# An encoder trunk on one Trainium2 core: three half tiles of the output projection ahead of the last head's first step in place of two

### Which function is being tuned?

```python
u = rmsnorm(x, norm_mix) @ w_in                  # 4 pool groups and 4 recurrent heads, columns of 128
pooled = multiscale_pool(u_pool, pool_w, pool_scale)             # 512 of the 1024 mix columns
heads  = hgrn2_mixer(u_q, u_ff, u_fb, u_i, u_g, ...)             # the other 512: two scans, forward and backward
x = x + concat([pooled, heads]) @ w_out          # the output projection
x = x + hierarchical_moe(rmsnorm(x, norm_ffn))   # top 1 of 4 groups, then top 2 of 8 experts
out = rmsnorm(x, norm_final)
```

### Which lines change?

The half tiles are handed out by a table, three in front of the first step and then 4, 4, 4, 4, 3, 2, where they were two in front and then 4, 4, 4, 4, 4, 2. All three engines that handle them follow the table. Within a step the order of the rest is kept: TensorE splits the step's first half tile around the state updates, VectorE and GpSimd take two half tiles, then the mixer output, then the others. Half tile 2 is added by VectorE behind the first step's state queries. Each step's half tiles now have numbers that are one higher, up to the fifth step.

```diff
-PARTS_PER_STEP = PARTS // NS
+PARTS_FIRST, PARTS_OF_STEP = 3, (4, 4, 4, 4, 3, 2)
+def parts_of_step(n):
+    first = PARTS_FIRST + sum(PARTS_OF_STEP[:n])
+    return range(first, first + PARTS_OF_STEP[n])
...
 # GpSimd
-                if not more:
-                    store_part(0)
-                    store_part(1)
+                for v in range(0 if more else PARTS_FIRST):
+                    store_part(v)
...
-                        store_part(PARTS_PER_STEP * n + 2)
-                        store_part(PARTS_PER_STEP * n + 3)
+                        for v in parts_of_step(n)[:2]:
+                            store_part(v)
...
-                    elif n + 1 < NS:
-                        store_part(PARTS_PER_STEP * n + 4)
-                        store_part(PARTS_PER_STEP * n + 5)
+                    else:
+                        for v in parts_of_step(n)[2:]:
+                            store_part(v)
...
 # VectorE
                     add_part(0)
                     add_part(1)
                 state_queries(h, 0)
+                for v in range(2, 2 if more else PARTS_FIRST):
+                    add_part(v)
...
-                        add_part(PARTS_PER_STEP * n + 2)
-                        add_part(PARTS_PER_STEP * n + 3)
+                        for v in parts_of_step(n)[:2]:
+                            add_part(v)
                     if d == FWD and g > 0:
                         mixer_output(h, g - 1)
-                    if not more and n + 1 < NS:
-                        add_part(PARTS_PER_STEP * n + 4)
-                        add_part(PARTS_PER_STEP * n + 5)
+                    for v in parts_of_step(n)[2:] if not more else ():
+                        add_part(v)
...
 # TensorE
                     part_of_tile(0, 2, PK)
-                    bank_for_part(1)
-                    part_of_tile(1)
+                    whole_parts(range(1, PARTS_FIRST))
...
-                    v = 2 * (2 * n + 1)
+                    v = parts_of_step(n)[0]
...
                         part_of_tile(v, 4, PK)
-                        bank_for_part(v + 1)
-                        part_of_tile(v + 1)
-                        if n + 1 < NS:
-                            first_part(2 * n + 2)
+                        whole_parts(parts_of_step(n)[1:])
                     block_outputs(h, n)
```

More of the change, by code:

```diff
@@ L46 @@
 PARTS = 2 * NT
-PARTS_PER_STEP = PARTS // NS
+PARTS_FIRST, PARTS_OF_STEP = 3, (4, 4, 4, 4, 3, 2)
+assert PARTS_FIRST + sum(PARTS_OF_STEP) == PARTS
+def parts_of_step(n):
+    first = PARTS_FIRST + sum(PARTS_OF_STEP[:n])
+    return range(first, first + PARTS_OF_STEP[n])
 N_GROUPS, PER_GROUP = 4, 8
@@ L1807, in part_of_tile, with whole_parts @@
                     last.then_inc(part_done, 1)
-            def first_part(t):
-                for v in (2 * t, 2 * t + 1):
+            def whole_parts(parts):
+                for v in parts:
                     bank_for_part(v)
```

### What does the profiler show before the change?

One profiled execution on the slowest core, in us unless ns is written; L12 is line 12 of the kernel. 1 busy time (PEld: TensorE's weight loads), 2 busy tenths in 40 slices (PEclk: granted clock), 3 DMA queues, 4 the chain that ended last, 5 costly groups with the idle time before them and its releaser, 6 DMA issues.

```text
span 1583.1 us, 32661 instructions
## 1 busy us (share of the span) xinstructions
PE 1482.8 (94%) x13888; PEld 939.9 (59%) x13888; DVE 528.8 (33%) x1113; ACT 394.1 (25%) x577; POOL 183.2 (12%) x244
## 2 busy tenths in 40 slices
PE   7999999999999997999993899999999999999990
PEld 3444445555555554455452777777777777777750
DVE  3860035535545554454458311111111111111114
ACT  4121035454445535122441100000000000000004
POOL 2011000110010010011100211111111111111110
PEclk9999999999999999999995799999999999999995
DMA  6132141132223224435582949999999999999958
GB/s 233 40 106 87 60 146 68 67 120 100 68 86 111 84 109 150 156 117 201 186 306 86 375 141 337 358 363 369 370 371 370 366 367 366 366 361 361 365 203 331
DMA packets 74688, 349.44 MB, mean 221 GB/s; under 512 B 9320, under 2 KB 22120, under 8 KB 62176
## 3 DMA queue, kind: packets, MB, share of 16 engines
q1 hardware_dynamic: 56624, 288.31, 48.6%
q0 software_dynamic: 17392, 58.18, 12.3%
q10 hardware_dynamic: 576, 1.59, 0.3%
HBM read 285.30 MB, written 62.75 MB: 220 GB/s over the span
## 4 chain that ended last, share of the span: by engine, by line
PE 52%; DVE 4%; DMA 2%; ACT 1%; issue 1%; DVEq 0%; SPq 0%; POOLq 0%; ACTq 0%
PE bank L1990 24%; PE bank L2008 14%; PE bank L1803 7%; PE bank L1876 2%; PE bank L1963 2%; DMA wup<-w 1%; PE bank L1894 1%; PE bank L1888 1%; ACT junk L1087 1%; PE bank L1746 0%; PE bank L2023 0%; DMA x_dram<-mid,sidx 0%; DVE early L1546 0%; PE bank L1755 0%; DMA wup<-x_dram 0%
## 5 line engine op out<-in xcount | busy, mean ns | idle before, releaser
L1654 PE MATMUL bank<-wide,mid 128*128 128x512 f32 x960 | 422.2, 594 | 0.9 <-issue 0.9
L1990 PEld LDWEIGHTS bank<-xgT,wup 128*64 128x64 f32 (+1 forms) x7680 | 385.9, 141 | 28.3 <-issue 19.8
L1990 PE MATMUL bank<-xgT,wup 128*64 128x96 f32 (+4 forms) x7680 | 393.2, 256 | 4.3 <-issue 2.9
L1654 PEld LDWEIGHTS bank<-wide,mid 128*128 128x128 f32 x960 | 179.4, 190 | 213.4 <-issue 212.7
L2008 PE MATMUL bank<-wide,hidT 128*128 128x512 f32 x512 | 225.6, 593 | 1.3 <-DVE mid L1587 1.3
L2008 PEld LDWEIGHTS bank<-wide,hidT 128*128 128x128 f32 x512 | 94.8, 190 | 109.2 <-issue 107.1
L1578 DVE TENSOR_TENSOR hidT<-sil,bank 128x512 f32<-128x512 f32 x30 | 20.6, 688 | 336.7 <-PE bank L1990 267.5
L1803 PE MATMUL bank<-early,mid 128*128 128x512 f32 x288 | 127.9, 598 | 2.3 <-issue 2.3
L1587 DVE TENSOR_SCALAR mid<-bank,gate_of 128x512 f32<-128x512 f32 x64 | 48.1, 751 | 191.7 <-PE bank L2008 191.6
L1070 ACT ACTIVATE sil<-bank 128x512 f32<-128x512 f32 x30 | 17.9, 597 | 374.0 <-PE bank L1990 374.0
L814 POOL DMA_INDIRECT x_dram<-mid,sidx x32 | 48.6, 1519 | 525.0 <-DVE gidx L1564 474.3
(11 more groups left out here) (256 smaller groups left out, 1263.3 us busy)
## 6 DMA issues: line engine op xcount, KB each, us to landing
wup<-w SPq DMA_DIRECT2D x64, 2048.0 KB, 16.9
wide<-w SPq DMA_DIRECT2D x32, 2048.0 KB, 10.5
u_dram<-ustage POOLq DMA_DIRECT2D x60, 256.0 KB, 2.3
rin<-u_dram SPq DMA_DIRECT2D x60, 256.0 KB, 4.5
mid<-w_in SPq DMA_DIRECT2D x23, 512.0 KB, 3.8
wide<-x_t SPq DMA_DIRECT2D x12, 512.0 KB, 11.6
mix_dram<-mixst POOLq DMA_DIRECT2D x24, 256.0 KB, 2.7
mid<-x_all SPq DMA_DIRECT2D x12, 512.0 KB, 5.5
```

What stands on the lines that cost most here:

```text
L1654: last = pe.matmul(PROJ[u % 3][:, :], wsec[:, slot, k, :], nT[:, k, g * GT:(g + 1) * GT], start=(k == 0), stop=(k == KT - 1))
L1990: last = pe.matmul(target[c0:c0 + wide_tile, at:at + rows], weights[:, s, k, f * P + c0:f * P + c0 + wide_tile], xgT[:, k, 0:rows], start= ...
```

### How long did it take before?

| | before |
|---|---|
| median of 3 runs | 1588.82 us (1584.62 to 1589.04) |
| the profiled execution | 1584.85 us, span 1583.1 us |
| granted clock of TensorE, mean | 0.968 |
| TensorE (PE) busy | 1482.8 us, 94% |
| VectorE (DVE) busy | 528.8 us, 33% |
| ScalarE (ACT) busy | 394.1 us, 25% |
| GpSimd (POOL) busy | 183.2 us, 12% |
| the half tiles' matmuls (L1803) | 288 rows, 127.9 us |
| last head's steps | about 600 to 766 us from the span's start |

### Did it help?

The edit hardly moved the run time (-0.48%).

| | before | after |
|---|---|---|
| median of 6 runs | 1586.87 us (1584.62 to 1589.04) | 1579.65 us (1577.58 to 1580.59) |
| the profiled execution, its span | 1584.85 us, 1583.1 us | 1580.59 us, 1578.8 us |
| granted clock of TensorE, mean | 0.968 | 0.973 |

The ratio is 0.9952, with a 95% interval of 0.9942 to 0.9963: 7.2 us less by the medians, 5.9 to 9.2 us by the interval.

A forecast was written before the change was run, and what follows sets the result against it. TensorE was taken to set the time, gapless except for the 5.95 us wait. The moved half tile (5.2 us) plus the clock (2.6 us) gave 7.8 us less, 1588.8 to 1581 us, range 1575.5 to 1586.5.

The forecast's parts named there:

- What bounds the kernel here: Last head's steps: TensorE runs without a gap except 5.95 us before the first step, ended only by its keys.
- The moved half tile: 12 matmuls go from the busy fifth step into the wait before the first step: 5.2 us less.
- The clock: First step, up to its long projection run: full clock instead of 0.62 after the shorter wait, 2.6 us less.
- The remaining idle time: Before the first step, 0.75 us of TensorE's 5.95 us wait is left once the half tile fills it.
- the chain to the keys: Before the first step: ScalarE and VectorE work from the previous head's last output, not needing the half tiles.
- The loads: Each step's next tile is requested about 12 us in, needed about 18.5 us in, with 4.5 us to landing.
- the way to a slower kernel: Next-tile load lands some 3 us late in each of first four steps: 12 us lost, about 1593 us, chance 0.04.
- VectorE's one more addition: VectorE adds one more half tile ahead of the second step's keys, which are needed over 15 us later.
- The remaining stages shift with it: Stages behind the last head's last step follow it as before and move earlier with it.

### Why was the prediction right, and where a term was not seen?

The kernel takes 7.2 us less (ratio 0.9952, interval 0.9942 to 0.9963), 1579.65 us where 1581 was forecast. The main cause is that a half tile of matmuls, 5.15 us of TensorE, moved from the busy fifth step into 5.95 us in which TensorE waited for the last head's first keys, of which 0.58 us are left; the second cause is that TensorE no longer leaves that wait at a low clock, worth 2.5 us. Two errors partly cancel in the 1581: the forecast started from 1588.8 us, the median of three runs, where six runs gave 1586.87, and its gain of 7.8 us was 0.6 us larger than the measured one.

- **What bounds the kernel here, right.** The forecast was that TensorE follows on without a gap through the head's six steps except for that one wait, and that only the keys end it. After the change the wait is 0.58 us, the steps still have no other gap, and the 5.15 us taken from the fifth step brought the next stage's first matmul as much closer to the first step. With a fourth half tile in front the kernel took 1579.39 us, the same within the runs' spread, and its first step began 23.19 us behind the head's first half tile, where it had begun 17.35 us behind it before: the wait has room for one, and whatever goes in beyond that delays the first step.
- **The moved half tile, right, 5.2 us forecast and 5.15 us measured.** The fifth step went from 25.90 to 20.75 us. That it is the filled wait, and not the shorter fifth step, was shown by giving the fifth step's half tile to the first step instead: 1586.75 us, ratio to before 1.0004 (0.9995 to 1.0014). With the third one in front taken from the first step, the trace shows the same stretch as with the change (135.3 us from the first transposes to the next stage, 142.99 before).
- **The clock, right, 2.6 us forecast and 2.5 us measured.** Behind the 5.95 us wait the first step's matmuls took 7.42 us at a granted clock of 0.62; behind 0.58 us of waiting they took 4.91 us at 1.00. A kernel that only computes one half tile twice to fill the wait, with no work moved, took 1584.47 us, ratio 0.9981 (0.9972 to 0.9991): 2.8 us less with more matmuls. By the Trainium skill, "TensorE: Matmul & The Clock Gate", section "Part 1: The HAM clock gate", the clock is either 1.2 or 2.4 GHz and "activity releases the throttle"; by that rule a mean of 0.62 is a stretch that was mostly at 1.2 GHz. The trace agrees: the first four transposes took 1.12 us in place of 0.60 in the second step, and the last eight matmuls of the stretch 1.05 us in both.
- **The remaining idle time, close, with one link of the chain not seen.** 0.75 us was forecast and 0.58 us came, although the keys were themselves 1.47 us later in the profiled execution, counted from the head's first half tile. That was missed, and it is not the work of the change: the head's first four matmuls took 2.58 us in place of 1.96, the mean square's two 1.91 in place of 1.02, and the keys wait for that mean square of the previous head's output. From its last matmul to the last of the keys it is 14.5 us in both kernels (608.27 to 622.75 us before, 608.89 to 623.36 after). The slow rows made TensorE's own half tiles later too, so that the rest of the wait hardly changed; with one half tile computed twice, where those rows ran at the full clock, 0.79 us were left. The kernel that took the half tile from the first step shows the slow rows as well (2.55 and 1.91 us), the other three do not, and one of these has four half tiles in front. The forecast told the chain to the keys as work of ScalarE and VectorE; these matmuls of TensorE are in it too, and the sum had no term for their clock.
- **The loads, right.** The load of the next tile into the same buffer, and with it the way to a slower kernel, cost nothing. It was issued at 635.61 us, 12.2 us into the first step (about 12 forecast), and TensorE has no gap at the half tile that needs it. VectorE's one more addition ahead of the second step's keys cost nothing either: these keys were written by 634.98 us, over 13 us before TensorE read them at 648.54. With the first step one half tile shorter still, the second step also followed without a gap.
- **"The remaining stages shift with it", right by the medians, not exactly in the profiled pair.** There the stages behind the recurrence took 820.05 us after and 817.3 before. The four other kernels had 818.8 (one half tile computed twice), 818.9 (the fifth step's half tile in the first step), 820.3 (the third in front taken from the first step) and 821.6 us (four in front) in one execution each; the three smallest have two half tiles in front, or two and the redundant one. The difference is not made where the last step hands over: up to the experts' first matmuls it is 118.51 us before and 118.53 after. It arises behind them, in the experts and the final norm, and what makes it stays open. The medians show no give-back: from the head's first half tile to the next stage the profiled executions had won 6.2 us with the change, and 2.5, 0.4, 6.2 and 7.0 us in the four others, in the order above; by the medians it is 7.2, 2.8, 0.6, 6.1 and 7.9 us. A give-back of about 1 us would be within the intervals.

### What carries over to other kernels?

A wait of the bounding engine is worth filling with work that is ready and that it must do anyway, from wherever its queue is full; here the gain was the smaller of the wait and the work, and it hardly mattered which of two busy steps gave the work. If the wait is long enough that TensorE comes out of it at a low clock, count the matmuls behind it at both clocks too: here that was a third of the gain, and it came even from work that was done twice. Look at how much of the wait is left before a second piece is moved.

### What did the runs show of the hardware?

Behind a wait of a little over 2 us the clock came out both ways. Ahead of the head's first half tile TensorE was idle for 2.14 to 2.40 us in all six profiled kernels. In four of them the matmuls behind it (four of the half tile, then the mean square's two) ran at a granted clock of 1.00 and the stretch from the first of them to where the half tile goes on took 2.65 us; in the other two, after idle times of 2.22 and 2.21 us, the clock was 0.65 and the stretch took 4.08 and 4.05 us. The longest of the six idle times, 2.40 us, was followed by the full clock, and so was another of 2.21 us, so the length of the wait alone did not decide it. By the Trainium skill, "TensorE: Matmul & The Clock Gate", section "Part 1: The HAM clock gate", the number of slow matmuls at a kernel's start is "run-variable". These traces agree in kind, in the middle of a kernel: the same six matmul rows behind nearly the same wait took 1.4 us more or less, in six kernels with one profiled execution each. Waits of 0.54 to 1.39 us straight ahead of the first step or of the fourth half tile were followed by a clock of 1.00 in all four kernels that had one. Behind waits of 5.94 and 5.95 us the first step's stretch had 0.65 and 0.62.

The low clock also came behind another wait, in all six kernels: in the stage behind the recurrence TensorE waited 2.58 to 3.52 us for a load of `mid`, and the four matmul rows behind it took 2.60 to 3.78 us at a granted clock of 0.50 to 0.74, where four such rows took 1.98 us behind waits of 0.33 to 0.86 us.
